# Two-layer hybrid encoder on eight cores: the second layer's W_in and first rows are prepared inside the first layer's last feed-forward group

## What was changed

The barrier between the layers goes; only the end of the kernel has one. W_in is loaded by five transfers that POOL issues and that cast to bfloat16 on the way, with no staging buffers; DVE alone scales it in place. For layer 1 this load is issued when the first layer's last group begins, into memory that the attention no longer uses, and the scaling and the fold stand between the gate and up products of that group (f = 2 to 15). The last group's four finished row tiles are normalised out of the buffers in which they were computed and turned beside its down products; x rows are read back only from tile 1 on. The PSUM banks of the last group's down products are others, and the first v products of layer 1 come ahead of its q and k products. In both layers, in stage A, the norms of the next tile are interleaved with the evacuations of this one, and POOL's and PE's order of the keys' products moves by some places; the DFT's edge rows ("n") are split in two units, and the loads of the DFT matrices stand a little earlier. The core of the diff:

```diff
-    a_xt = sp.ring(4, 1024)
-    a_hb = sp.ring(4, 1024, BF16)
-    a_stage = sp.ring(4, 544)
+    winv = sp.bf16(8 * INP).rearrange("p (c n) -> p c n", c=8)
...
+    fwt = sp.bf16(4 * 512)
     zrow = sp.bf16(512, 1)
     YTs = arena[:, WD:WD + 8192].bitcast(BF16).rearrange("p (g s) -> p g s", g=4)
-    fwt = Space(WD + 8448, ARENA_COLS).bf16(4 * 512)
     fw = fwt.rearrange("p (g c) -> p g c", g=4)
 
...
     s_hb = sig("dve_hb")
...
-        return a_stage[kk % 4][:, 0:32].rearrange("p (k n) -> p k n", k=2)
+    def rows(l, t, j):
+        if l == 0 or t > 0:
+            return a_xt[j]
+        return xs[(28 + POS[j]) % 7]
+
+    def normed(l, t, j):
+        if l == 0 or t > 0:
+            return a_hb[j]
+        return e_hT[:, j * 1024:(j + 1) * 1024]
+
+    def down_bank(g, j):
+        return (0, 6, 4, 6)[j] if g == 7 else (0, 6, 6, 4)[j]
 
...
         e.drain().then_inc(*s_phase(l, ph, who))
-        n = (l + 1) * 5
...
         e.wait_ge(s_phase.sem, n)
...
         def proj_bank(l, u):
-            if u >= 4:
+            if l > 0 and u < 12:
+                if u == 5:
+                    w.wait_ge(s_u, l - 1, 8 * NF - 1)
+                elif u in (6, 7):
+                    w.wait_ge(s_rt1, l - 1, "f", 30)
+                elif u > 0:
+                    w.wait_ge(*proj_out(l, {1: 5, 2: 6, 3: 7, 4: 0, 8: 4, 9: 1, 10: 2, 11: 3}[u]))
+            elif u >= 4:
                 w.wait_ge(*proj_out(l, u - 4))
             return bank[2 + u % 4]
...
+        def turn(l, c):
+            w.wait_ge(s_wsc, l, 0, c)
+            if c >= 2:
+                w.wait_ge(*wfT_out(l, c - 2))
+            elif l == 0:
+                w.wait_ge(s_hT, l, 0, 2 + c)
+            tp = bank[c % 2 + (4 if l else 0)].bitcast(BF16)
+            for g in range(4):
+                i = e.transpose(out=tp[:, blk(g)], in_=winv[:, c, blk(g)], identity=identb)
+            i.then_inc(*s_wfT(l, c))
+
+        def fold_w(l, c):
+            w.wait_ge(*wfT_out(l, c))
+            if c >= 2:
+                w.wait_ge(*wz_out(l, c - 2))
+            for g in range(4):
+                i = e.matmul(bank[6 + c % 2], lhsT=wfTs[l > 0][:, c, blk(g)], rhs=mzs[l > 0][:, g, :], start=g == 0, stop=g == 3)
+            i.then_inc(*s_wz(l, c))
+
...
-            for j in range(4):
-                transposes(l, 0, j)
+            if l == 0:
+                for j in range(4):
+                    transposes(l, 0, j)
             for t in range(8):
-                u = t * NU
                 hT = a_hT[t % 2]
-                w.wait_ge(s_hT, l, t, 3)
 
                 def block(bi):
-                    k0 = WORDER.index(bi) * 8
-                    w.wait_ge(s_wact, l, "in", k0 + 7)
-                    w.wait_ge(s_wdve, l, "in", k0 + 6)
-
-                def wide(off, m):
+                    w.wait_ge(s_wsc, l, bi, 7)
+
+                def wide(off, m, u):
                     pb = proj_bank(l, u)
                     for c in range(8):
                         i = e.matmul(pb[0:m, :], lhsT=winv[:, c, off:off + m], rhs=hT[:, c, :, 0:256], start=c == 0, stop=c == 7)
                     i.then_inc(*s_psA(l, u))
 
+                def project_v(j):
+                    pb = proj_bank(l, t * NU + 5 + j)
+                    for c in range(8):
+                        i = e.matmul(pb, lhsT=hT[:, c, j // 2, blk(j % 2)], rhs=winv[:, c, 1024:1536], start=c == 0, stop=c == 7)
+                    i.then_inc(*s_psA(l, t * NU + 5 + j))
+
+                ahead = 3 if l > 0 and t == 0 else 0
+                if ahead:
+                    block(2)
+                    w.wait_ge(s_hT, l, 0, 0)
+                    project_v(0)
+                    project_v(1)
+                    w.wait_ge(s_hT, l, 0, 2)
+                    project_v(2)
+                    w.wait_ge(s_silu, l - 1, 8 * NF - 1)
+                w.wait_ge(s_hT, l, t, 3)
                 block(1)
-                for off in (512, 640, 768, 896):
-                    wide(off, 128)
-                    u += 1
+                for n in range(4):
+                    wide(512 + 128 * n, 128, t * NU + n)
                 block(4)
                 w.wait_ge(s_wpad, l)
-                wide(2048, 64)
-                u += 1
+                wide(2048, 64, t * NU + 4)
+                if t == 0 and l == 0:
+                    w.wait_ge(s_mz, l)
+                    turn(l, 0)
+                    turn(l, 1)
+                    for c in range(8):
+                        fold_w(l, c)
+                        if c + 2 < 8:
+                            turn(l, c + 2)
                 if t == 0:
-                    block(0)
-                    w.wait_ge(s_mz, l)
-
-                    def turn(c):
-                        if c >= 2:
-                            w.wait_ge(*wfT_out(l, c - 2))
-                        else:
-                            w.wait_ge(s_hT, l, 0, 2 + c)
-                        tp = bank[c % 2].bitcast(BF16)
-                        for g in range(4):
-                            i = e.transpose(out=tp[:, blk(g)], in_=winv[:, c, blk(g)], identity=identb)
-                        i.then_inc(*s_wfT(l, c))
-
-                    turn(0)
-                    turn(1)
-                    for c in range(8):
-                        w.wait_ge(*wfT_out(l, c))
-                        if c >= 2:
-                            w.wait_ge(*wz_out(l, c - 2))
-                        for g in range(4):
-                            i = e.matmul(bank[6 + c % 2], lhsT=wfT[:, c, blk(g)], rhs=mz[:, g, :], start=g == 0, stop=g == 3)
-                        i.then_inc(*s_wz(l, c))
-                        if c + 2 < 8:
-                            turn(c + 2)
                     w.wait_ge(*wz_out(l, 6))
                     w.wait_ge(*wz_out(l, 7))
                 block(2)
-                for j in range(4):
-                    pb = proj_bank(l, u)
-                    for c in range(8):
-                        i = e.matmul(pb, lhsT=hT[:, c, j // 2, blk(j % 2)], rhs=winv[:, c, 1024:1536], start=c == 0, stop=c == 7)
-                    i.then_inc(*s_psA(l, u))
-                    u += 1
-                    if j % 2 and t + 1 < 8:
+                for j in range(ahead, 4):
+                    project_v(j)
+                    if ahead:
+                        for i in range(4):
+                            transposes(l, 1, i)
+                    elif j % 2 and t + 1 < 8:
                         transposes(l, t + 1, j - 1)
                         transposes(l, t + 1, j)
                     if j == 1 and t > 0:
                         w.wait_ge(s_wal, l, 3)
                         logits_a(l, t - 1)
+                u = t * NU + 9
                 if t == 7:
                     logits_a(l, 7)
                 block(3)
...
-                b0 = (0, 6, 6, 4)[j]
+                b0 = down_bank(g, j)
                 n = 0
                 if j == 0:
                     w.wait_ge(s_u, l, g * NF + 20)
                 if j == 1 and g + 1 < 8:
                     w.wait_ge(s_oln, l, g + 1, 3)
-                if j == 2:
+                if g == 7 and j == 1 and l + 1 < DEPTH:
+                    w.wait_ge(*wz_out(l + 1, 6))
+                    w.wait_ge(*wz_out(l + 1, 7))
+                if j == 2 and g < 7:
                     w.wait_ge(s_rt1, l, "f", 4 * g + 1)
+                if j == 2 and g == 7:
+                    w.wait_ge(s_rt1, l, "d", 31)
+                if j == 3 and g == 7:
+                    w.wait_ge(s_rt1, l, "f", 29)
                 if j == 3 and g + 1 < 8:
...
+                last = g == 7 and l + 1 < DEPTH
+                if last:
+                    transposes(l + 1, 0, 1)
                 down(g, 2)
                 if nxt:
                     turn_h(g + 1, 2)
                     turn_h(g + 1, 3)
+                if last:
+                    transposes(l + 1, 0, 0)
                 down(g, 3)
+                if last:
+                    transposes(l + 1, 0, 2)
+                    transposes(l + 1, 0, 3)
...
+                    if g == 7 and l + 1 < DEPTH:
+                        if 8 <= f < 16:
+                            if f == 8:
+                                w.wait_ge(s_rt1, l, "f", 27)
+                            fold_w(l + 1, f - 8)
+                        if 7 <= f < 15:
+                            if f == 7:
+                                w.wait_ge(s_mz, l + 1)
+                                w.wait_ge(s_rt1, l, "f", 27)
+                            turn(l + 1, f - 7)
...
+        def norm_a(l, t, j):
+            if l == 0 or t > 0:
+                w.wait_ge(s_x[j], l, t)
+                if t > 1 or (t > 0 and l == 0):
+                    w.wait_ge(s_tr, l, "a", t - 1, j)
+            else:
+                w.wait_ge(s_rx, l - 1, "f", 28 + POS[j])
+            sumsq(l, "a", 4 * t + j, rows(l, t, j), normed(l, t, j))
+
+        def hT_a(l, t, js):
+            for j in js:
+                w.wait_ge(s_tr, l, "a", t, j)
```

(196 more changed lines are left out.)

176 lines of the change are left out of this document (80 added, 96 removed).

## The computation

```python
DEPTH = 2
for l in range(DEPTH):
    h = rmsnorm(x, norm_mix_pre[l])
    p = h @ w_in[l]                     # [4096, 1024] @ [1024, 2080]
    fp, qp, kp, vp, gp, af, ab = jnp.split(p, IN_OFFSETS, axis=-1)
    y_f = fourier_mix(fp)               # real part of a 2-D DFT over (4096 tokens, 128 channels of a group)
    y_g = gla_bidirectional(h, qp, kp, vp, gp, af, ab, ...)   # gated linear attention both ways, chunks of 64
    m = jnp.concatenate([y_f, y_g], axis=-1) @ w_out[l]
    x = x + rmsnorm(m, norm_mix_post[l])
    h2 = rmsnorm(x, norm_ffn_pre[l])
    f = (silu(h2 @ w_ffn_gate[l]) * (h2 @ w_ffn_up[l])) @ w_ffn_down[l]   # inner width 2816
    x = x + rmsnorm(f, norm_ffn_post[l])
```

## The kernel as it stood

| quantity | before |
|---|---|
| median time of 2 runs | 3241.31 us (3241.04 to 3241.59) |
| the profiled execution's own time | 3265.47 us |
| its span on the slowest core (core 5) | 3263.9 us |
| spans of the eight cores | 3210.4 to 3263.9 us |
| PE busy | 2901.5 us (89%) |
| DVE, ACT, POOL busy | 1376.9, 1182.6, 548.6 us |
| chain that ended last | PE 70%, ACT 8%, DVE 7%, issue 6%, DMA 6% |
| L907 ACT, sum of squares of one [128, 1024] tile from PSUM | 1018 ns |
| L907 ACT, the same from on-chip memory | 1045 ns |
| L1178 and L1180 DVE, scale and residual add of one tile | 1283 and 1225 ns |
| L892, L897, L809 PE, one matmul of 512 columns | 387, 384, 385 ns |
| transfer of an x tile (512 KB) issued by POOL, issue to landing | 7.9 us |

### Profiler output for the unedited kernel

How to read it: one execution, slowest core, us unless ns; L and a number is a source line. 1 busy time by engine, 2 the same in 40 slices (tenths; PEclk the granted TensorE clock), 3 DMA queues, 4 the chain that set the end, 5 groups by cost and what they waited for, 6 DMA issues and landing times.

```text
span 3263.9 us, 46068 instructions; the slowest of 8 cores (3210.4 to 3263.9 us)
## 1 busy us (share of the span) xinstructions
PE 2901.5 (89%) x15822; PEld 1360.8 (42%) x15822; DVE 1376.9 (42%) x1838; ACT 1182.6 (36%) x2361; POOL 548.6 (17%) x706
## 2 busy tenths in 40 slices
PE   3888778999999999999658887799999999999997
PEld 1444334444444444444224443344444444444443
DVE  2334562535435353542123446535445353544411
ACT  3565441423324142332145644323324242332311
POOL 0244311101111020100003443111111020111000
PEclk8999989999999999999879998899999999999987
DMA  5699647333342433333156895553342433334230
GB/s 161 146 193 146 160 132 199 130 126 128 114 149 97 146 129 128 127 110 116 60 168 136 191 154 145 162 169 135 109 152 97 148 126 124 134 107 152 78 110 26
DMA packets 211189, 434.29 MB, mean 133 GB/s; under 512 B 22257, under 2 KB 139442, under 8 KB 187410
## 3 DMA queue, kind: packets, MB, share of 16 engines
q1 hardware_dynamic: 128658, 298.77, 27.7%
q0 software_dynamic: 82304, 132.57, 18.5%
HBM read 401.56 MB, written 91.62 MB: 151 GB/s over the span
## 4 chain that ended last, share of the span: by engine, by line
PE 70%; ACT 8%; DVE 7%; issue 6%; DMA 6%; SPq 1%; POOL 1%; POOLq 0%; ACTq 0%; DVEq 0%
PE psum L892 19%; PE psum L897 18%; PE psum L809 12%; PE psum L774 7%; PE psum L649 5%; ACT arena L907 3%; DVE arena L1190 2%; PE psum L691 2%; DMA qT_d<-arena 2%; DMA arena<-w_in 1%; DVE arena L1178 1%; DMA arena<-gu_d 1%; ACT arena L919 1%; PE psum L556 1%; DMA yt_d<-arena 1%
## 5 line engine op out<-in xcount | busy, mean ns | idle before, releaser
L892 PE MATMUL psum<-arena 128*128 128x512 bf16 x2816 | 684.9, 387 | 28.0 <-DMA arena<-gu_d 18.8
L897 PE MATMUL psum<-arena 128*128 128x512 bf16 x2816 | 677.1, 384 | 0.0
L1535 DVE TENSOR_TENSOR arena<-psum,arena 128x512 bf16<-128x512 f32 x352 | 243.4, 692 | 947.8 <-PE psum L897 947.8
L809 PE MATMUL psum<-arena 128*128 128x512 bf16 x2816 | 636.5, 385 | 7.1 <-DVE arena L1178 7.1
L1160 ACT ACTIVATE arena<-psum 128x512 bf16<-128x512 f32 x352 | 210.4, 598 | 1089.6 <-PE psum L892 1069.2
L897 PEld LDWEIGHTS psum<-arena 128*128 128x128 bf16 x2816 | 278.7, 99 | 342.4 <-issue 34.1
L809 PEld LDWEIGHTS psum<-arena 128*128 128x128 bf16 x2816 | 276.1, 99 | 346.6 <-issue 52.6
L892 PEld LDWEIGHTS psum<-arena 128*128 128x128 bf16 x2816 | 265.5, 99 | 349.9 <-issue 66.6
L649 PE MATMUL psum<-arena 128*128 128x512 bf16 (+1 forms) x1152 | 287.1, 406 | 70.6 <-DVE arena L1300 67.6
L1178 DVE SCALAR_TENSOR_TENSOR arena<-psum,arena 128x1024 f32<-128x1024 f32 x128 | 164.2, 1283 | 212.9 <-ACT arena L911 208.2
L907 ACT ACTIVATE arena<-psum 128x1024 bf16<-128x1024 f32 x128 | 130.4, 1018 | 305.6 <-PE psum L809 214.8
(11 more groups left out here) (134 smaller groups left out, 2551.5 us busy)
## 6 DMA issues: line engine op xcount, KB each, us to landing
arena<-gu_d SPq DMA_DIRECT2D x176, 1024.0 KB, 5.4
arena<-x SPq DMA_DIRECT2D x32, 512.0 KB, 11.8
arena<-w_in SPq DMA_DIRECT2D x64, 256.0 KB, 4.0
arena<-c_dft SPq DMA_DIRECT2D x16, 1024.0 KB, 16.9
arena<-x POOLq DMA_DIRECT2D x32, 512.0 KB, 7.9
xb_d<-arena POOLq DMA_DIRECT2D x32, 512.0 KB, 3.0
arena<-xb_d SPq DMA_DIRECT2D x32, 512.0 KB, 9.6
arena<-xb_d POOLq DMA_DIRECT2D x32, 512.0 KB, 7.8
```

Source lines behind the costliest of these rows:

```text
L809: i = e.matmul(bank[b0 + hf], lhsT=uTv[:, f, blk(j)], rhs=wdv[:, f, hf * 512:(hf + 1) * 512], start=f == 0, stop=f == NF - 1)
L892: i = e.matmul(pg, lhsT=wv[:, 0, c, fs], rhs=e_hTv[:, c, :], start=c == 0, stop=c == 7)
L897: i = e.matmul(pu, lhsT=wv[:, 1, c, fs], rhs=e_hTv[:, c, :], start=c == 0, stop=c == 7)
L1535: e.tensor_tensor(out=uTv[:, f, :], in0=bank[1 + (f % 2) * 2], in1=r_sg[f % 2], op=ALU.mult).then_inc(*s_u(l, n))
```

## Measured

The edit saved 3.0% of the run time.

The kernel after takes 3145.28 us (median), the kernel before 3241.8 us (median, measured beside it). The ratio is 0.9699, with a 95% interval of 0.9685 to 0.9713: 3.0% faster, about 97 us. (Disturbed executions are left out of every ratio here, but not out of the medians beside them.) The time lies 10 us above the forecast of 3135 us and inside its range.

A forecast was written before the change was run, and what follows sets the result against it. PE was taken to bound the groups, loads and casts the border and start. Border 63, start 20 and stage A 25 us sum to 108 us, so 3133 us; predicted 3135 us, range 3100 to 3180.

The forecast's parts named there:

- three terms of the sum: Border between the layers 63 us, start 20 us, stage A of both layers 25 us; together 108 us.
- The border: Last down products to layer 1's first g products: hiding the loads shortens the 100.6 us gap by about 63 us.
- what cannot be hidden: At the border: last row tile's chain, about 9 us, plus 5 us for banks and tile 1's reloaded rows.
- wait between the down products: Layer 0's last group: PE's wait of 3.7 us goes with the new banks, counted as 4 us.
- The start: Stretch before layer 0's first g products, ending at 97.8 us: casting transfers bring weights sooner, taken as 20 us.
- Transfers without a staging ring should bring the weights sooner: At the kernel's start: five casting transfers without a staging ring deliver the weights earlier, taken as 20 us.
- Stage A: Stage A of both layers: fewer waits for evacuations and POOL's keys, about 40 us in all, counted as 25.
- mostly go: Stage A, 90 to 400 us: most of 18.0 us of evacuation waits vanish, no longer standing behind four norms.
- a third: Stage A: perhaps a third of the 21.3 us that PE waits for POOL's keys goes.
- The rival: Slow cast lands W_in late, fold halts PE in last group, start grows 30 us: about 3195 us; within 2%, chance 0.12.

## Looking back

### Why the prediction was right, and where it was wrong

The prediction said 3135 us, and 3145 us were measured: 97 us faster instead of 106. The direction and the main cause held. The main cause is the border between the layers: together with the group before it, it shrank from 219.1 to 167.1 us, 52.0 of the 97.9 us by which the stages became shorter. All three terms of the sum were off in size: the border and the start gave 11 and 15 us less than forecast, stage A 9 us more. That the total came within 10 us is in part luck: stage A's surplus and 5.3 us in the last group of layer 1, which has the new banks too and which the prediction left out, made up for about half of the shortfall.

**The border: 63 us forecast, 52.0 measured.** The prediction took the 100.6 us from the last down product to the first g products of layer 1, left 27 us in as work and 14 us as what cannot be hidden (last row tile's chain, banks, reloaded rows), and added 4 us for a wait between the down products. These terms came out near or better. The idle time left at the border is about 9 us instead of 14, 7.0 us of it for the last row's chain. The work is about 30 us instead of 27: 20.6 us at the border, and in the last group 8.7 us of fold (eight times 0.86 + 0.22 us between starts) and 0.9 us for the two sets of transposes between its down products. (The 80 matmuls that the prediction counted ahead of the fold are 72; it is the transposes that take longer than its 3 us.) The wait between the down products gave 5.5 us instead of 3.7, since the matmuls behind it had also run slower (88 in 20.49 us instead of 19.16).

The term that was missed is the waits which the preparation brings into the last group; the prediction put them at nothing. With the barrier and the loads behind it put back, the group took 114.1 us, so the preparation costs 23.3 us there, of which fold and transposes are 9.6. The other 13.7 us are waits that PE took over from the engines that prepare, and slower matmuls behind them. The slowest core waited 6.1 us (1.70 and three times 1.45) for DVE's copies of the turned W_in. It waited 6.94 us more because DVE stood at its first scaling, whose W_in landed 18.5 us after its issue, in front of the u products; and for six microseconds after that the granted clock was 0.67, which cost 2.6 us (3.57 and 2.79 us for eight matmuls instead of 1.89). On the four cores where W_in landed after only 11.4 to 12.5 us, PE waited 3.0 to 5.3 us at the first product of the fold instead, for copies that DVE made only after it had stood at the second W_in transfer. With the scaling begun three pairs later, the group shrank by 6.8 us, to 130.6 us. With the fold one pair later its waits vanished and the group was 6 us shorter where W_in landed late; the two cores that then had no wait at all took 124 us, 114.1 and 9.6.

**What the border's gain is made of.** The prediction ascribed it to hiding. With the barrier, the late loads and the late fold put back, half of the gain stayed: border 79.2 us instead of 99.5, last group 114.1 us instead of 119.6. What that kernel kept are the casting transfers from POOL's queue, the interleaved norms and the new banks. In the kernel before, SP took 33.90 us to issue the first 24 pieces of W_in through its four staging buffers, the next tile's rows stood behind them, and all four norms of that tile stood ahead of the evacuations; PE idled 18.68 us for these. That the staging buffers alone are to blame was not tried. Hiding is worth 49.5 us less the 23.3 us that it costs, that is 26.2 us.

**The start: 20 us forecast, 5.2 measured.** This step failed. "Transfers without a staging ring should bring the weights sooner" looked at W_in alone. W_in did come sooner (all of it by 48.6 us instead of 94.1), but it was no longer what the start waited for. The casting load is issued at 1.65 us and keeps the DMA engines busy (a share of 0.9 or more from 11 to 44 us), and the small constants (norm weights, 4 bytes an element) issued behind x by SP crawl beside it: single issues took SP up to 8.2 us instead of at most 2.3, and ACT's first norm, which waits for all of them, started at 48.6 us where it had been about 20. When W_in's load was held back until the constants had landed, the start took 73.7 us instead of 91.9. So the step's mechanism was good for 23 us, and the order of the issues took 18 us of them away. The Trainium skill (DMA: Bandwidth & Descriptors, "Rules for kernel authors") says that a transfer whose last dimension is not contiguous lowers to one descriptor per element. The trace is in line with it: the four norm loads hold 4 x 1024 elements, and 6801 of the 9274 packets in the first 48 us of before are under 512 bytes. The Trainium skill (DMA: Bandwidth & Descriptors, "Queues, rings and completion order") states that each DMA engine takes turns between its queues packet by packet; that SP's tiny packets stand against POOL's large ones in this way fits what is seen, but no run here shows the turns themselves.

**Stage A: 25 us forecast, 34.3 measured** (33.0 without two cores of before that ran at a lower granted clock). The right places, with the wrong weights. The prediction let the evacuation waits "mostly go" and gave a third to the waits for POOL's keys. Undone singly, the keys' order was worth 24.0 us over both layers and the norms' order 13.8 us, each known to within some microseconds only. The keys' waits fell from 20.6 to 3.7 us in layer 0. The evacuation waits did not fall in layer 0: on the slowest core 17.4 us are left of 18.0, of which 16.8 are a new, single wait for the store of q, beside the casting of gate and up weights (9 to 17 us over the eight cores). In layer 1 they fell from 14.9 to 7.9 us.

**The rival** was that the cast in POOL's queue would be so slow that W_in lands late, which halts the last group and lengthens the start. It showed in small: PE's waits in the last group came to 7.6 to 13.1 us by core, and the start lost most of its gain. It did not outweigh the rest.

### What to carry to other kernels

Work that is hidden inside a saturated stretch is not free even where the engines have room: an engine that works in order hands each of its waits to whoever it also serves. Here 9.6 us of hidden work brought 13.7 us of waits and slower matmuls with it. So put the first instruction that waits for a late transfer behind the time at which the transfer is known to land, and leave one iteration between a product and the copy that it needs.

Before a barrier is hidden at some cost, look at what makes it long: half of this border's gain came without hiding anything, from loads that no longer hold up the next rows in one queue, from norms that no longer stand ahead of evacuations, and from other PSUM banks. And when a bulk load is made faster or earlier, look at which small loads the first instruction waits for, and issue them first.

### What the runs showed of the hardware

- Loads of the norm weights, element by element, issued from SP, are delayed strongly by a bulk casting load of POOL beside them: the last constant was in at 47.3 us beside it, and at 16.9 us ahead of it.
- The queued casting transfers of W_in landed 11 to 48 us after their issue (all cores and kernels), though POOL took only about 0.9 us to issue each; single float32 pieces of up to 256 KB took 1.6 to 10.7 us. The whole W_in was still sooner in place than as 40 pieces through four buffers: 45.9 us after the first issue instead of 77.5 at the border.
- The first W_in transfer of the last group landed 11.4 to 12.5 us after its issue on four cores of the chip and 17.7 to 18.6 us on the other four, in one execution of one program. In three kernels, different cores were the late ones.
- After 3.69 us of idle PE the granted clock was 0.50 for 2.4 us, and after 6.94 us it was 0.67 on the mean of six, with PE busy in both.
